# The last stage without TensorE and ScalarE: pairs added by accumulating DMAs, the second norm on VectorE

## The chip, the cores and the metric

The kernel runs on one core of one Trainium2 chip. The time is the device time of one execution in microseconds. A core has TensorE (PE; its weight loads are PEld), VectorE (DVE), ScalarE (ACT), GpSimd (POOL) and SyncE (SP), each with its own queue of instructions, which run side by side and wait for each other by semaphores. A DMA that SP issues is described to the DMA engines by hardware, one that POOL issues by software on POOL; both kinds show in the profile under their issuing queue.

## The reference, cut to what matters

One step of an encoder layer over 1024 prompt tokens and 64 sample tokens, each with 1024 features, all in f32. What counts here is its end:

```python
h = layer_norm(ALPHA * x + attention(x), ln1_g, ln1_b)
# each token goes to two of 32 experts, with a gate each:
y = layer_norm(ALPHA * h + gate0 * expert_a(h) + gate1 * expert_b(h), ln2_g, ln2_b)

def layer_norm(x, g, b):
    mu = mean(x); var = mean((x - mu) ** 2)
    return (x - mu) * rsqrt(var + EPS_LN) * g + b
```

## The kernel before

The kernel works in stages, and tokens lie in nine tiles: t = 0 to 7 are 128 prompt tokens each, t = 8 the 64 sample tokens (`rows_of(t)` is 128 or 64, `NT` is 8). A token is a partition, its 1024 features lie along it. Each engine has its own program, in the order written; `wait_ge` and `need` are its waits, `then_inc` the count at the end of an instruction. `p` is always t modulo 2.

Projections and attention leave their result in `merged`, an SBUF tensor of [128, 9, 1024] values, one slot per tile.

The router stage (664 to 850 us) runs over the nine tiles, on all engines with an offset of up to three tiles (`body3`). TensorE projects a tile of `merged`; VectorE adds the residual, which SP loaded into `xr[p]` (`load_xr`), and normalises it (`layer1`); POOL adds the bias and so writes h over `xr[p]` (L1667, counted by `h_done`). TensorE then transposes h (`hT_of`, `hT_made`) for the router, and ScalarE copies it into the tile's slot of `merged`, which is free by then (`h_copy`, `hm_done`). From that slot SP stores h into `h_d` in DRAM (L540), since the experts gather their rows there. SP loads the residual of tile t + 1 once tile t - 1, which had the same buffer, is transposed and copied (L528, L529).

The expert stage (850 to 1230 us) goes over 32 experts: POOL gathers rows of h, TensorE multiplies, ScalarE and VectorE scale the result by the gate into `y`, and POOL scatters the rows of `y` into `pair_d` in DRAM. This has [2 x 1088, 1024] values: row n is token n's first expert, row 1088 + n its second. The counts `y_s` tell which scatters have landed.

The last stage begins when all scatters have landed (L581, L582), with a buffer `yy[t]` of [128, 2, 1024] values for each tile:

- SP loads both halves of each tile's pair into `yy[t]`, nine DMAs (L586, `f_in[t]`).
- TensorE adds the two halves into PSUM by eight multiplications with the identity matrix a tile (L950, `sum_made`).
- VectorE adds ALPHA times h from `merged` (L1609), takes mean and variance (`bn_stats` L1614 twice, `bn_aggr` L1616, `fstat`).
- POOL works out the inverse root of the variance in two instructions (`rsqrt`, L1637 and L1638), and minus mean times inverse root in two more (L1755, L1756, `frstd`).
- ScalarE scales and shifts the tile by these (L1211, `fnorm`).
- VectorE multiplies by `g2b`, the gains spread over all partitions (`fin_mul`, L1621, `fmul`), one tile behind its statistics.
- POOL adds `b2b`, the biases (L1760, `fin_done`), also one tile behind, and SP stores the tile (L591).

Of the kernel before, what the change touches and what calls it, by code (L numbers as in the profile page):

```python
# [29 lines left out]
P = 128  # L30
# [109 lines left out]
def build(nc, a, out):  # L140
    with ExitStack() as ctx:  # L141
# [26 lines left out]
        for s in range(2):  # L168
# [147 lines left out]
            y_lo y_hi add_done fstat frstd fmul fin_done f_out sum_made sum_read fnorm ln2_in""".split()  # L316
# [35 lines left out]
        def _(sp):  # L352
# [174 lines left out]
            def load_xr(t, p):  # L527
                need(sp, S["hT_made"], t - 1)  # L528
                need(sp, S["hm_done"], t - 1)  # L529
                R = rows_of(t)  # L530
                src = a["x_sample"][0] if R == DEC else a["x_prompt"][0, bass.ds(t * P, P), :]
                sp.dma_start(xr[p][0:R, :], src).then_inc(xr_s[p], 16)

            def body3(t, p):
                if is_tile(t + 1, NT):
                    load_xr(t + 1, 1 - p)
                if is_tile(t, NT):
                    R = rows_of(t)
                    sp.wait_ge(S["hm_done"], t + 1)
                    sp.dma_start(h_d[bass.ds(t * P, R), :], merged[0:R, bass.ds(t, 1), :].rearrange("p a d -> p (a d)")).then_inc(h_st[p], 16)  # L540
# [40 lines left out]
            sp.wait_ge(y_s[0], n * (NE // 2) * 16)  # L581
            sp.wait_ge(y_s[1], n * (NE // 2) * 16)  # L582

            for t in range(NT + 1):
                R = rows_of(t)
                sp.dma_start(yy[t][0:R], pair_d.rearrange("(k n) d -> n k d", k=2)[t * P:t * P + R]).then_inc(f_in[t], 16)  # L586
            for t in range(NT + 1):
# [3 lines left out]
                sp.dma_start(dst, yy[t][0:R, 0, :]).then_inc(S["f_out"], 16)  # L591
# [4 lines left out]
        def _(pe):  # L596
# [347 lines left out]
            for t in range(NT + 1):  # L944
                R, b = rows_of(t), 2 * (t % 4)
                pe.wait_ge(f_in[t], 16)
                need(pe, S["sum_read"], t - 3)
                for half in range(2):
                    for k in range(2):
                        mm = pe.matmul(ps[0:R, b + half, :], const[0:R, C_ID:C_ID + R], yy[t][0:R, k, 512 * half:512 * (half + 1)],  # L950
                                       start=k == 0, stop=k == 1)
                mm.then_inc(S["sum_made"], 1)


        @block.scalar
        def _(act):
# [182 lines left out]
            def h_copy(t, p):  # L1139
# [3 lines left out]
                copy(merged[0:R, bass.ds(t, 1), :].rearrange("p a d -> p (a d)"), xr[p][0:R, :]).then_inc(S["hm_done"], 1)  # L1143
# [63 lines left out]
            act.wait_ge(S["ln2_in"], 32)  # L1207
            for t in range(NT + 1):
                R = rows_of(t)
                act.wait_ge(S["frstd"], 2 * t + 2)  # L1210
                nc.scalar.activation(yy[t][0:R, 1, :], yy[t][0:R, 0, :], ACT.Identity, bias=fve[t][0:R, :],  # L1211
                                     scale=frs[t][0:R, :]).then_inc(S["fnorm"], 1)
# [3 lines left out]
        def _(ve_):  # L1216
# [387 lines left out]
            ve_.wait_ge(S["ln2_in"], 32)  # L1604
# [211 lines left out]
```

## Time and profile before

| what | value |
|---|---|
| three timed executions | 1294.39, 1299.49 and 1302.13 us; median 1299.49 us |
| the profiled execution, by its span from the first to the last instruction | 1295.3 us |
| busy share of the span: PE, PEld, DVE, ACT, POOL | 90%, 61%, 42%, 27%, 15% |
| DMA over the span | 204.02 MB, 158 GB/s |
| DMA issued by SP; by POOL | 185.42 MB; 17.88 MB |
| last scatter landed; last output store issued | 1229.9 us; 1288.33 us |

All views are of the one profiled execution, and their times are microseconds from the start of its span. Busy shares are means over stages with different limits. The change lies in the last 65 us, where TensorE's 90% say nothing; the rows below are therefore cut to that stage, but for those of the router stage that the change also touches and those that serve as prices.

### The profile page before, as it was taken

The numbers are of one execution on the slowest core, as the hardware profiler recorded it, in microseconds if no ns is written. First come the engines' busy times: TensorE is split into PE (matmuls) and PEld (weight loads), VectorE is DVE, ScalarE is ACT, GpSimd is POOL, SyncE is SP. The second block draws the span as 40 slices with busy tenths as digits, with TensorE's granted clock in tenths as the row PEclk, the third lists the DMA queues.
The fourth block names the chain that finished last, engine by engine and source line by source line (L and its number), as shares of the span: only waits on it lengthen the run. The fifth ranks groups of instructions, "written<-read, shape, count | busy, mean of one in ns | idle before, by whom it ended". The sixth has DMA issues, their size and how long they took to land. (4 is left out here: it accounts for less than half of the span.)

```text
span 1295.3 us, 16601 instructions
## 1 busy us (share of the span) xinstructions
PE 1170.6 (90%) x5385; PEld 793.8 (61%) x5385; DVE 549.1 (42%) x1494; ACT 346.3 (27%) x787; POOL 199.5 (15%) x210
## 2 busy tenths in 40 slices
PE   5799999999599999999969999459999999999881
PEld 4588888888287878666648887334444444444330
DVE  2422222222256565788856787712211112221166
ACT  2312222222145454555542221101111111111111
POOL 0100000000061000000012432211111111111147
PEclk9799999999899999999979988679999999999986
DMA  8612222222791313111021111357999998889082
GB/s 274 204 39 87 87 87 86 86 79 70 183 339 41 79 39 100 61 60 61 1 71 50 66 65 52 111 181 272 340 353 339 322 331 304 307 312 320 25 316 98
DMA packets 174089, 204.02 MB, mean 158 GB/s; under 512 B 46032, under 2 KB 143760, under 8 KB 174032
## 3 DMA queue, kind: packets, MB, share of 16 engines
q1 hardware_dynamic: 164240, 185.42, 44.5%
q0 software_dynamic: 9792, 17.88, 3.7%
q8 instruction: 31, 0.51, 0.2%
q14 instruction: 26, 0.21, 0.1%
HBM read 171.75 MB, written 47.23 MB: 169 GB/s over the span
## 5 line engine op out<-in xcount | busy, mean ns | idle before, releaser
L902 PE MATMUL ps<-wgu,hgT 128*128 128x512 f32 x512 | 226.9, 596 | 1.5 <-DVE hgT L1561 1.5
L745 PE MATMUL ps<-hk,hq 64*128 64x512 f32 (+9 forms) x416 | 156.1, 502 | 8.5 <-DMA hv<-v_d 4.0
L902 PEld LDWEIGHTS ps<-wgu,hgT 128*128 128x128 f32 x512 | 95.4, 191 | 110.3 <-issue 110.3
L629 PE MATMUL ps<-w_in_sb,xT 128*128 128x512 f32 (+2 forms) x360 | 134.2, 373 | 9.5 <-DVE w_in_rest L1290 9.5
L629 PE MATMUL ps<-w_in_sb,xTl 128*128 128x512 f32 (+2 forms) x360 | 128.8, 358 | 0.0
L776 PEld LDWEIGHTS ps<-hv,pT 128*128 128x128 f32 (+2 forms) x936 | 115.3, 190 | 21.1 <-issue 8.8
L629 PE MATMUL ps<-w_in_rest,xT 128*128 128x512 f32 (+2 forms) x360 | 127.8, 355 | 0.0
L1083 ACT ACTIVATE pr<-ps,nmax 128x1024 f32<-128x1024 f32 (+5 forms) x144 | 102.7, 713 | 84.1 <-DVE nmax L1360 69.2
L776 PE MATMUL ps<-hv,pT 128*128 128x64 f32 (+5 forms) x936 | 121.3, 274 | 0.0
L920 PE MATMUL ps<-wdn,hidT 128*128 128x512 f32 x256 | 115.3, 593 | 1.1 <-DVE hidT L1573 1.1
L1360 DVE TENSOR_REDUCE nmax<-ps 128x1 f32<-128x1024 f32 (+5 forms) x144 | 104.3, 726 | 8.6 <-PE ps L745 4.2
L1567 DVE TENSOR_TENSOR hid<-sil,ps 128x256 f32<-128x256 f32 x32 | 13.5, 421 | 206.0 <-ACT sil L1184 206.0
L745 PEld LDWEIGHTS ps<-hk,hq 96*128 96x128 f32 (+3 forms) x416 | 63.8, 184 | 58.0 <-issue 38.6
L629 PEld LDWEIGHTS ps<-w_in_sb,xT 128*128 128x128 f32 x360 | 69.0, 192 | 20.9 <-DVE w_in_rest L1290 10.1
L629 PEld LDWEIGHTS ps<-w_in_rest,xT 128*128 128x128 f32 x360 | 69.2, 192 | 11.7 <-issue 2.2
L920 PEld LDWEIGHTS ps<-wdn,hidT 128*128 128x128 f32 x256 | 46.2, 190 | 47.7 <-issue 46.4
L629 PEld LDWEIGHTS ps<-w_in_sb,xTl 128*128 128x128 f32 x360 | 68.9, 191 | 9.5
L599 PE MATMUL ps<-const,pr 128*128 128x128 f32 (+2 forms) x468 | 71.0, 278 | 2.9 <-DVE pr L1375 2.9
L958 ACT ACTIVATE pT<-ps 128x512 f32<-128x512 f32 (+2 forms) x120 | 53.8, 459 | 72.0 <-PE ps L599 71.9
L1724 POOL DMA_INDIRECT pair_d<-y,tab x32 | 32.3, 1009 | 252.8 <-DVE y L1579 244.2
L1184 ACT ACTIVATE sil<-ps 128x256 f32<-128x256 f32 x32 | 12.3, 384 | 205.9 <-PE ps L902 205.9
L599 PEld LDWEIGHTS ps<-const,pr 128*128 128x128 f32 (+2 forms) x468 | 52.9, 147 | 20.1 <-issue 9.1
(178 smaller groups left out, 1534.1 us busy)
## 6 DMA issues: line engine op xcount, KB each, us to landing
wgu<-in_w_exp_gate SPq DMA_DIRECT2D x32, 1024.0 KB, 7.3
wgu<-in_w_exp_up SPq DMA_DIRECT2D x32, 1024.0 KB, 10.6
wdn<-in_w_exp_down SPq DMA_DIRECT2D x32, 1024.0 KB, 13.6
yy<-pair_d SPq DMA_DIRECT2D x8, 1024.0 KB, 12.5
w_in_raw<-in_w_in SPq DMA_DIRECT2D x3, 2048.0 KB, 10.2
x_in<-in_x_prompt SPq DMA_DIRECT2D x8, 512.0 KB, 3.2
w_raw<-in_w_out SPq DMA_DIRECT2D x1, 4096.0 KB, 14.9
xr<-in_x_prompt SPq DMA_DIRECT2D x8, 512.0 KB, 3.3
```

The lines of the kernel that those rows point to most:

```text
L599: return pe.transpose(ps[0:n, bank, col:col + R], src, const[0:R, C_ID:C_ID + R])
L629: mm = pe.matmul(ps[:, bank, 0:n], x[p][:, k, :].bitcast(F32R), w[:, k, c0:c0 + n].bitcast(F32R), start=k == 0 and i == 0, stop=k == KD - ...
L745: mm = pe.matmul(ps[0:R, 2 * pair + c0 // 512, 0:c1 - c0], hq[a.hp][m * DD:m * DD + width, a.i * P:a.i * P + R], hk[a.hp][m * DD:m * DD + ...
L776: mm = pe.matmul(ps[0:a.rows, 6 + a.p, 0:V], pT[a.p][0:w, b, 0:a.rows], hv[a.hp][0:w, vb, 0:V], start=b == 0, stop=b == a.blocks - 1)
L902: mm = pe.matmul(ps[:, p, :], hgT[p][:, k, :], wgu[w][:, k, :], start=k == 0, stop=k == KD - 1)
L920: mm = pe.matmul(ps[:, 5 + half, :], hidT[p][:, k, :], wdn[s % SLOTS][:, k, 512 * half:512 * (half + 1)], start=k == 0, stop=k == 1)
L958: return nc.scalar.activation(dst, src, ACT.Copy, scale=1.0 if scale is None else scale)
L1083: nc.scalar.activation(pr[a.p][m][0:a.rows, 0:a.keys], sc, ACT.Exp, bias=nmax[pair][0:a.rows, :], accum_out=psums[a.p6][m][0:a.rows, :]).t ...
L1184: nc.scalar.activation(sil[p][:], ps[:, p, 0:FE], ACT.Silu).then_inc(S["silu_done"], 1)
L1360: v.tensor_reduce(nmax[pair][0:a.rows, :], sc[:, 0:a.keys], AX.X, ALU.max, negate=True).then_inc(S["max_done"], 1)
L1567: v.tensor_tensor(hid[p][:], sil[p][:], ps[:, p, FE:2 * FE], ALU.mult).then_inc(S["hid_done"], 1)
L1724: g.indirect_dma_start(pair_d, bass.IndirectOffsetOnAxis(ap=tab[s][:, 1:2], axis=0), y[p][:], None, bounds_check=2 * TOK - 1, oob_is_err=F ...
```

## The change

The pairs are no longer loaded into `yy`. POOL issues DMAs with an accumulate operation, which add the DRAM rows to what lies in SBUF: first the nine first halves of `pair_d` onto the tiles' slots of `merged`, then, tile by tile, once its first half has landed, the second half. `f_in[t]` counts 16 for each half, and VectorE's statistics wait for 32. For this `merged` has to hold ALPHA times h already, so ScalarE's copy in the router stage gets the factor ALPHA, and SP stores h from `xr[p]` instead; a residual may be loaded into `xr[p]` only when the store from it has landed (`h_st[p]`). The normalisation is two VectorE instructions a tile: (sum - mean) * gain into half 0 of `yy[t]`, then that times the inverse root, plus bias, into half 1, which SP stores. POOL keeps the two instructions of the inverse root. TensorE and ScalarE have no part in the last stage.

```diff
             def load_xr(t, p):
+                need(sp, h_st[p], 16 * (t // 2))
+                if not isinstance(t, int):
+                    settle(sp)
                 need(sp, S["hT_made"], t - 1)
                 need(sp, S["hm_done"], t - 1)
...
-                    sp.wait_ge(S["hm_done"], t + 1)
-                    sp.dma_start(h_d[bass.ds(t * P, R), :], merged[0:R, bass.ds(t, 1), :].rearrange("p a d -> p (a d)")).then_inc(h_st[p], 16)
+                    sp.wait_ge(S["h_done"], t + 1)
+                    sp.dma_start(h_d[bass.ds(t * P, R), :], xr[p][0:R, :]).then_inc(h_st[p], 16)
...
-            sp.wait_ge(y_s[0], n * (NE // 2) * 16)
-            sp.wait_ge(y_s[1], n * (NE // 2) * 16)
-
-            for t in range(NT + 1):
-                R = rows_of(t)
-                sp.dma_start(yy[t][0:R], pair_d.rearrange("(k n) d -> n k d", k=2)[t * P:t * P + R]).then_inc(f_in[t], 16)
...
-                sp.dma_start(dst, yy[t][0:R, 0, :]).then_inc(S["f_out"], 16)
+                sp.dma_start(dst, yy[t][0:R, 1, :]).then_inc(S["f_out"], 16)
...
-            for t in range(NT + 1):
-                R, b = rows_of(t), 2 * (t % 4)
-                pe.wait_ge(f_in[t], 16)
-                need(pe, S["sum_read"], t - 3)
...
-                copy(merged[0:R, bass.ds(t, 1), :].rearrange("p a d -> p (a d)"), xr[p][0:R, :]).then_inc(S["hm_done"], 1)
+                copy(merged[0:R, bass.ds(t, 1), :].rearrange("p a d -> p (a d)"), xr[p][0:R, :], ALPHA).then_inc(S["hm_done"], 1)
...
-                nc.scalar.activation(yy[t][0:R, 1, :], yy[t][0:R, 0, :], ACT.Identity, bias=fve[t][0:R, :],
-                                     scale=frs[t][0:R, :]).then_inc(S["fnorm"], 1)
...
             def fin_stats(t):
                 R = rows_of(t)
-                ve_.wait_ge(S["sum_made"], t + 1)
-                b = 2 * (t % 4)
-                v.scalar_tensor_tensor(out=yy[t][0:R, 0, :], in0=merged[0:R, t, :], scalar=ALPHA,
-                                       in1=ps[0:R, b:b + 2, :].rearrange("p b c -> p (b c)"),
-                                       op0=ALU.mult, op1=ALU.add).then_inc(S["sum_read"], 1)
-                ve_.wait_ge(S["sum_read"], t + 1)
+                ve_.wait_ge(f_in[t], 32)
                 for half in range(2):
-                    ch.inc(v.bn_stats(fst[t][0:R, half, :], yy[t][0:R, 0, 512 * half:512 * (half + 1)]))
+                    ch.inc(v.bn_stats(fst[t][0:R, half, :], merged[0:R, t, 512 * half:512 * (half + 1)]))
                 ch.wait()
                 v.bn_aggr(fmv[t][0:R, :], fst[t][0:R].rearrange("p a b -> p (a b)")).then_inc(S["fstat"], 1)
 
-            def fin_mul(t):
-                R = rows_of(t)
-                ve_.wait_ge(S["fnorm"], t + 1)
-                v.tensor_tensor(yy[t][0:R, 1, :], yy[t][0:R, 1, :], g2b[0:R, :], ALU.mult).then_inc(S["fmul"], 1)
+            def fin_scale(t):
+                R = rows_of(t)
+                ve_.wait_ge(S["fstat"], t + 1)
+                v.scalar_tensor_tensor(out=yy[t][0:R, 0, :], in0=merged[0:R, t, :], scalar=fmv[t][0:R, 0:1],
+                                       in1=g2b[0:R, :], op0=ALU.subtract, op1=ALU.mult).then_inc(S["fmul"], 1)
+
+            def fin_shift(t):
+                R = rows_of(t)
+                ve_.wait_ge(S["frstd"], t + 1)
+                ve_.wait_ge(S["fmul"], t + 1)
+                v.scalar_tensor_tensor(out=yy[t][0:R, 1, :], in0=yy[t][0:R, 0, :], scalar=frs[t][0:R, :],
+                                       in1=b2b[0:R, :], op0=ALU.mult, op1=ALU.add).then_inc(S["fin_done"], 1)
...
             for t in range(NT + 2):
                 if t <= NT:
                     fin_stats(t)
+                    fin_scale(t)
                 if t >= 1:
-                    fin_mul(t - 1)
+                    fin_shift(t - 1)
...
-                    ch(g.tensor_tensor(fve[t][0:R, :], fmv[t][0:R, 0:1], frs[t][0:R, :], ALU.mult))
-                    g.tensor_scalar(fve[t][0:R, :], fve[t][0:R, :], -1.0, None, ALU.mult).then_inc(S["frstd"], 1)
-                if t >= 1:
-                    R, u = rows_of(t - 1), t - 1
-                    po.wait_ge(S["fmul"], t)
-                    g.tensor_tensor(yy[u][0:R, 0, :], yy[u][0:R, 1, :], b2b[0:R, :], ALU.add).then_inc(S["fin_done"], 1)
+            def add_pair(t, k):
+                R = rows_of(t)
+                settle(po)
+                g.dma_start(merged[0:R, t, :], pair_d[k * TOK + t * P:k * TOK + t * P + R, :], accum_op=ALU.add).then_inc(f_in[t], 16)
+
+            po.wait_ge(y_s[0], n * (NE // 2) * 16)
+            po.wait_ge(y_s[1], n * (NE // 2) * 16)
+            po.wait_ge(S["hm_done"], NT + 1)
+            for t in range(NT + 1):
+                add_pair(t, 0)
+            for t in range(NT + 1):
+                po.wait_ge(f_in[t], 16)
+                add_pair(t, 1)
+
+            for t in range(NT + 1):
+                R = rows_of(t)
+                po.wait_ge(S["fstat"], t + 1)
+                rsqrt(frs[t][0:R, :], fmv[t][0:R, 1:2], fve[t][0:R, :], R, 1, 1.0, EPS_LN).then_inc(S["frstd"], 1)
```

## Rows read from the trace of the kernel before

**Rows 1.** The chain of waits from the last scatter on: start us, us, what.

```profile
core 0 of [0], span 1295.3 us
by line: POOL yy L1760 18.2%; issue 14.1%; PE ps L950 13.3%; POOL fve L1637 12.1%; DMA yy<-pair_d 7.8%; POOL frs L1638 6.7%; DMA pair_d<-y,tab 3.7%; POOLq L141 3.4%; POOL fve L1756 2.6%; POOL fve L1755 2.3%; DVE fst L1614 1.9%; DVE yy L1609
...
1227.33 2.58 DMA pair_d<-y,tab
...
1229.97 5.39 DMA yy<-pair_d
...
```

**Rows 2.** Single instructions of the last stage: start us, us, engine, line, operation, idle before.

```profile
...
1241.27 1.22 DVE L1609 SCALAR_TENSOR_TENSOR yy<-merged,ps 128x1024 f32<-128x1024 f32 x1 [14.79 <-PE ps L950]
...
1244.25 0.19 POOL L1637 TENSOR_SCALAR fve<-fmv 128x1 f32<-128x1 f32 x1 [15.96 <-issue]
...
1247.34 1.17 DVE L1621 TENSOR_TENSOR yy<-yy,g2b 128x1024 f32<-128x1024 f32 x1
...
1256.88 1.05 POOL L1637 TENSOR_SCALAR fve<-fmv 128x1 f32<-128x1 f32 x1
...
1257.81 1.21 DVE L1609 SCALAR_TENSOR_TENSOR yy<-merged,ps 128x1024 f32<-128x1024 f32 x1
...
1259.05 1.29 DVE L1614 BATCH_NORM_STATS2 fst<-yy 128x6 f32<-128x512 f32 x2
1259.12 2.36 POOL L1760 TENSOR_TENSOR yy<-yy,b2b 128x1024 f32<-128x1024 f32 x1
...
1260.37 0.21 DVE L1616 BATCH_NORM_AGGREGATE fmv<-fst 128x2 f32<-128x12 f32 x1
1260.50 2.06 DVE L1621 TENSOR_TENSOR yy<-yy,g2b 128x1024 f32<-128x1024 f32 x1
...
1261.56 1.05 POOL L1637 TENSOR_SCALAR fve<-fmv 128x1 f32<-128x1 f32 x1
...
1288.33 0.53 SPq L591 DMA_DIRECT2D out_y_sample<-yy  x1
```

**Rows 3.** Windows over the loads of the pairs; DMA share and GB/s last.

```profile
...
core 0: us, PE busy (x) PEld busy (x) DVE busy (x) ACT busy (x) POOL busy (x), PEclk, DMA share, GB/s
...
1235.00:1250.00 15.00, 14.60 (x29) 6.41 (x30) 7.97 (x11) 1.41 (x2) 3.33 (x9) 0.85 1.03 412
1250.00:1257.00 7.00, 7.00 (x18) 3.16 (x17) 6.90 (x9) 2.31 (x2) 6.58 (x7) 1.00 0.95 287
...
```

**Rows 4.** The last stage by line: busy us, mean ns, idle before.

```profile
...
L950 PE MATMUL ps<-yy,const 128*128 128x512 f32 (+1 forms) x72 | 33.4, 625 | 9.9 <-DMA yy<-pair_d 9.9
...
L1211 ACT ACTIVATE yy<-yy,fve,frs 128x1024 f32<-128x1024 f32 (+1 forms) x9 | 11.2, 1241 | 46.2 <-POOL fve L1756 46.2
...
L1638 POOL TENSOR_TENSOR frs<-fve,const 128x1 f32<-128x1 f32 (+1 forms) x9 | 5.1, 567 | 0.8
...
```

**Rows 5.** DMA issues of the whole kernel: KB each, median us to landing.

```profile
...
xr<-in_x_prompt SPq DMA_DIRECT2D x8, 512.0 KB, 3.3
h_d<-merged SPq DMA_DIRECT2D x8, 512.0 KB, 2.6
...
```

**Rows 6.** Two indirect transfers issued by POOL in the router stage, single instructions.

```profile
...
726.08 1.24 POOL L1676 DMA_INDIRECT list_d<-entry,row  x1 [3.09 <-issue]
727.63 0.97 POOL L1676 DMA_INDIRECT list_d<-entry,row  x1 [0.30 <-issue]
...
```

**Rows 7.** Single instructions of the router stage, POOL, SP and ScalarE.

```profile
...
693.52 2.40 POOL L1667 TENSOR_TENSOR xr<-r,b1b 128x1024 f32<-128x1024 f32 x1 [2.19 <-DVE r L1466]
...
697.04 0.35 SPq L540 DMA_DIRECT2D h_d<-merged  x1
...
699.75 0.33 SPq L532 DMA_DIRECT2D xr<-in_x_prompt  x1
...
789.71 1.07 ACT L958 ACTIVATE merged<-xr 128x1024 f32<-128x1024 f32 x1 [5.66 <-POOL xr L1667]
...
```

**Rows 8.** VectorE by line and form: the same two-tile instruction in the attention stage.

```profile
...
L1375 DVE SCALAR_TENSOR_TENSOR pr<-pr,mixc,pr 128x1024 f32<-128x1024 f32 x4 | 5.1, 1285 | 0.1
...
```

More of the change, by code:

```diff
@@ L315, in build @@
             hg_zero hgT_made hgT_copied gu_made silu_done hid_done hidT_made hidT_copied dn_made
-            y_lo y_hi add_done fstat frstd fmul fin_done f_out sum_made sum_read fnorm ln2_in""".split()
+            y_lo y_hi add_done fstat frstd fmul fin_done f_out fnorm ln2_in""".split()
         S = {n: sem(n) for n in names}
@@ L942, in _ @@
             down(E - 1, TABS - 1)
-            for t in range(NT + 1):
-                R, b = rows_of(t), 2 * (t % 4)
-                pe.wait_ge(f_in[t], 16)
-                need(pe, S["sum_read"], t - 3)
[L948 to L952, printed above, removed]
         @block.scalar
@@ L1206, in _ @@
             y_copy(n * NE - 1, TABS - 1)
-            act.wait_ge(S["ln2_in"], 32)
-            for t in range(NT + 1):
-                R = rows_of(t)
-                act.wait_ge(S["frstd"], 2 * t + 2)
-                nc.scalar.activation(yy[t][0:R, 1, :], yy[t][0:R, 0, :], ACT.Identity, bias=fve[t][0:R, :],
-                                     scale=frs[t][0:R, :]).then_inc(S["fnorm"], 1)
         @block.vector
@@ L1602, in _ @@
             y_copy(E - 1, TABS - 1)
-            ve_.wait_ge(S["ln2_in"], 32)
             def fin_stats(t):
                 R = rows_of(t)
-                ve_.wait_ge(S["sum_made"], t + 1)
-                b = 2 * (t % 4)
-                v.scalar_tensor_tensor(out=yy[t][0:R, 0, :], in0=merged[0:R, t, :], scalar=ALPHA,
-                                       in1=ps[0:R, b:b + 2, :].rearrange("p b c -> p (b c)"),
-                                       op0=ALU.mult, op1=ALU.add).then_inc(S["sum_read"], 1)
-                ve_.wait_ge(S["sum_read"], t + 1)
+                ve_.wait_ge(f_in[t], 32)
                 for half in range(2):
-                    ch.inc(v.bn_stats(fst[t][0:R, half, :], yy[t][0:R, 0, 512 * half:512 * (half + 1)]))
+                    ch.inc(v.bn_stats(fst[t][0:R, half, :], merged[0:R, t, 512 * half:512 * (half + 1)]))
                 ch.wait()
                 v.bn_aggr(fmv[t][0:R, :], fst[t][0:R].rearrange("p a b -> p (a b)")).then_inc(S["fstat"], 1)
-            def fin_mul(t):
+            def fin_scale(t):
                 R = rows_of(t)
-                ve_.wait_ge(S["fnorm"], t + 1)
-                v.tensor_tensor(yy[t][0:R, 1, :], yy[t][0:R, 1, :], g2b[0:R, :], ALU.mult).then_inc(S["fmul"], 1)
+                ve_.wait_ge(S["fstat"], t + 1)
[7 more added lines that the diff above has]
+                                       in1=b2b[0:R, :], op0=ALU.mult, op1=ALU.add).then_inc(S["fin_done"], 1)
+            ve_.wait_ge(S["ln2_in"], 32)
             for t in range(NT + 2):
@@ L1744, in _ @@
                 scatter(n * NE - k, TABS - k)
-            po.wait_ge(S["ln2_in"], 32)
-            for t in range(NT + 2):
-                if t <= NT:
-                    R = rows_of(t)
-                    po.wait_ge(S["fstat"], t + 1)
-                    g_ = rsqrt(frs[t][0:R, :], fmv[t][0:R, 1:2], fve[t][0:R, :], R, 1, 1.0, EPS_LN)
-                    g_.then_inc(S["frstd"], 1)
-                    po.wait_ge(S["frstd"], 2 * t + 1)
-                    ch(g.tensor_tensor(fve[t][0:R, :], fmv[t][0:R, 0:1], frs[t][0:R, :], ALU.mult))
-                    g.tensor_scalar(fve[t][0:R, :], fve[t][0:R, :], -1.0, None, ALU.mult).then_inc(S["frstd"], 1)
-                if t >= 1:
-                    R, u = rows_of(t - 1), t - 1
-                    po.wait_ge(S["fmul"], t)
-                    g.tensor_tensor(yy[u][0:R, 0, :], yy[u][0:R, 1, :], b2b[0:R, :], ALU.add).then_inc(S["fin_done"], 1)
+            def add_pair(t, k):
[14 more added lines that the diff above has]
+                rsqrt(frs[t][0:R, :], fmv[t][0:R, 1:2], fve[t][0:R, :], R, 1, 1.0, EPS_LN).then_inc(S["frstd"], 1)
 def const_table():
```

## The prediction, made before the result was known

> **What bounds the kernel now.** I read the page's slices and the windows of the end first, then the chain of waits, then the last stage's instructions by line, and last the single instructions of one tile. The change sits almost wholly behind the last scatter of expert rows, which lands at 1229.9 us [rows 1]. From there to the end of the span at 1295.3 us lie 65.4 us, and the reader is to see three pieces in them.
>
> The head: the first pair tile is loaded (issued at 1229.97, landed after 5.39 us), TensorE adds its two halves, and VectorE starts the first tile at 1241.27 us [rows 1, 2]. That is 11.3 us after the first load was issued. Behind it the other loads run on: the 16 DMA engines are full (share 1.03) at 412 GB/s, and all nine have landed by about 1257 us [rows 3].
>
> The body: nine tiles at a fixed pace. POOL's L1637 starts at 1256.88 and again at 1261.56 us, so a tile takes 4.68 us [rows 2]. In the chain this is nearly all POOL [rows 1]: the two steps of the inverse root, two more small ones, and the full-width add of L1760 at 2.36 us. VectorE is pulled into it. Its L1621 takes 1.17 us alone but 2.06 us in the body: it starts at 1260.50, POOL's add runs from 1259.12 to 1261.48, and L1621 ends 1.1 us after that add. POOL's small L1637, 0.19 us alone, then takes 1.05 us and ends with L1621 [rows 2]. So an instruction of either engine that reads two full tiles of SBUF makes the other's wait for it.
>
> The tail: VectorE starts the first tile at 1241.27, nine paces of 4.68 us end at 1283.4, and the last output store is issued at 1288.33 us [rows 2]. From there to 1295.3 us come its landing and the closing of the program, 7.0 us that the change leaves alone.
>
> TensorE (33.4 us) and ScalarE (11.2 us) are busy in this stage [rows 4], but after the head neither ends a wait in the chain. What counts is when VectorE can begin its first tile, what a tile then costs on VectorE and POOL, and the tail.
>
> **Part 1: the head, where the pairs are added.** The nine loads and 72 matmuls go. In their place POOL issues nine adding transfers of 512 KB for the first halves, then for each tile waits until the first has landed and issues the second. VectorE may begin tile 0 only when its second transfer has landed, and that one stands in the queue behind all nine first ones: it is the tenth of eighteen.
>
> No row shows an adding transfer. From below, it costs what a plain one does when the engines are full: 524,288 bytes at 412 GB/s are 1.27 us [rows 3]. From above, it runs with no overlap: a 512 KB load landing by itself takes 3.3 us, and if its store must follow, 2.6 us more, 5.9 us together [rows 5]. I take twice the full-rate row, 2.54 us: every 4 KB row has now to be fetched from DRAM and its old content from SBUF too, and the engines were already full with one fetch. This lies nearer to the full-rate row than to the lone ones, as eighteen transfers stand in one queue.
>
> The Trainium skill (Collectives: The Full Stack, section "The bandwidth ceiling: the fold count and why AG ≠ RS ≠ AR") says that an adding transfer emits two reads for each write on the same ring, and gives 62.28 against 32.35 GB/s for copying and adding, a factor of 1.93. An estimate by that page is 1.27 x 1.93 = 2.45 us a transfer, 0.9 us less over the ten than my value.
>
> Issuing costs POOL 0.97 to 1.24 us with 0.30 us between two, by its indirect transfers [rows 6]; from below I take 0.33 us as SP's issues show [rows 7]. Eighteen at 1.3 us are 23 us; the transfers are 18 x 2.54 = 46 us long, so issuing hides beneath them, up to 2.5 us each. POOL's wait for a first half costs nothing either: eight others stand in the queue while it lasts. Behind these waits on POOL stand only the inverse roots.
>
> A lone load has 3.3 - 1.3 = 2.0 us besides its bytes, and POOL's issue is some 0.7 us longer than SP's. So tile 0 is ready at 1229.97 + 2.7 + 10 x 2.54 = 1258.1 us, against 1241.27 us now: **16.8 us later**.
>
> **Part 2: a tile on VectorE.** The add of residual and pair (L1609, 1.21 us) goes, as do ScalarE's scaling and POOL's two small steps and its 2.36 us add. VectorE does two statistics (1.29 us), their merge (0.21 us), and two instructions that each read two full tiles of SBUF. The nearest row of that form, L1375 on 128x1024, has 1.285 us [rows 8]; the bound below is L1609 with one of its inputs in PSUM, 1.21 us. With four gaps of 0.03 us, as between the instructions of one tile [rows 2], that is 1.29 + 0.21 + 2 x 1.285 + 0.12 = 4.19 us (4.04 at the lower bound).
>
> POOL keeps the inverse root: 0.19 us and 0.57 us [rows 2, 4]. By the lock seen above its first step waits out the scaling of the same tile, slips in ahead of the next VectorE instruction and pushes that one by some 0.19 us; its second step runs beneath the statistics of the next tile. Bounds are 0 and 0.76 us a tile; I take 0.19, so 4.38 us a tile and 39.4 us for nine, **2.7 us less** than the 42.1 us now. Transfers deliver a tile each 2.54 us, so they are never awaited again; at more than 4.4 us a transfer they would set the pace instead.
>
> **Part 3: the tail.** Now it is 1288.33 - 1283.4 = 4.9 us, as the last tile still goes through ScalarE, VectorE and POOL. After the change the last shift waits only for POOL's second step (0.57 us and the hand-over, some 0.75 us): **4.2 us less**.
>
> **Part 4: the edits in the router stage.** The multiplication by ALPHA goes into ScalarE's copy, which is the same ACTIVATE with another constant: nothing, bounded by the 1.07 us that it takes [rows 7], and cover is POOL and VectorE, which are late there. The h store now leaves from xr once POOL's add is done, about 1.1 us earlier, and loading xr for the tile after next waits for that store to land. The tightest place is the first: POOL's add ends at 695.92 us, the store would land some 2.7 us later, 698.6 us [rows 5], and the load leaves at 699.75 us, kept until then by TensorE's transposes, which need the same add [rows 7]. That is 1 us of cover; a store later than that would push a load that lands 3.3 us after its issue and is read only once the next tile's projection is done. Behind the waiting load on SP stands only the next tile's h store, which waits for a later add anyway. Nothing either way.
>
> **The sum.** +16.8 - 2.7 - 4.2 = +9.9 us: the last store is issued at 1298.2 us and the span is 1305.2 us. The profiled execution, by its span, lies 4.2 us under the median of the three runs, inside their spread; carried over to the median, 1299.5 + 9.9 = 1309 us. One execution against another can't tell less than about 0.5%, 6.5 us, from no change.
>
> **The rivals.**
> A. Adding is as quick as copying (1.27 us): the fetch from SBUF goes beside that from DRAM. For it speaks that the 412 GB/s may be a limit of DRAM alone; against it that share 1.03 shows the DMA engines themselves full. Then POOL's issuing sets the head: the tenth issue at 1229.97 + 9 x 1.3 = 1241.7, landed 4.0 us later at 1245.7 us. POOL is free for the roots only after eighteen issues, 1253.4 us, which makes VectorE wait some 2.8 us at its first shift (1251.5 against 1254.3). The end is 1245.7 + 2.8 + 39.4 + 0.75 = 1288.7, +0.3 us: 1300 us, not slower. This is the case on the other side; it decides as soon as a transfer takes less than 2.2 us (+6.5 us at that point). With issues of 0.33 us and VectorE at its lower bound besides, the first tile is ready at 1245.4 and the end, 9 x 4.04 + 0.75 us on, is 1282.5: -5.8 us, 1294 us, about the most that can be won.
> B. Little overlap: the read, the add and the write of a row hold an engine one after another, so that a transfer takes 3.3 us or more. For it speaks that the destination is read and written in the same transfer, which none of the rows does. At 3.3 us the head ends at 1265.7 and the sum is +17.5 us: 1317 us. Above 4.4 us the eighteen set the end: at 5.9 us the last tile is ready at 1338.9, +55 us with its 4 us of VectorE, 1354 us.
> C. The lock costs its upper bound, as POOL's both steps push VectorE: 9 x 0.57 = 5.1 us on top, 1314 us. In the body now POOL's short steps are the ones that wait, which speaks against it.
>
> **How the numbers follow.** The forecast (2.2 to 3 us a transfer) has 0.46, A with all below 2.2 us 0.28, B 0.22 (a third of it above 4 us), C 0.04. The forecast's own range is 1306 to 1314 us. A gives the low end, 1296 us, between its two sums; B up to 4 us a transfer gives 1324 us. Faster by over 0.5% needs all of A at its best and a little more: 0.06. Within 0.5%: the rest of A and a little of the forecast, 0.27. Slower: 0.67.
>
> **What would show it.** In the trace after: VectorE's first statistics of the last stage near 1258 us; the DMA share full from 1231 to some 1277 us while the bytes moved in it stand at about half of 412 GB/s (or at 412 if destination reads are counted); from the second tile on, statistics starting 4.4 us apart with no wait on a transfer; the scale and shift at 1.2 to 1.3 us, POOL's L1637 near 1 us; the last store 0.75 us later than the last tile's scaling and the shift before it. First statistics before 1250 us would prove A, a wait for a transfer at each tile the upper part of B, and a shift of 2 us C. A router stage that ends later than before would prove part 4 wrong.

## The result, and the profile after

The changed kernel takes 1307.85 us, the median of 18 runs (1297.43 to 1319.88), against 1298.93 us for the kernel before in as many runs (1292.41 to 1308.38). The ratio is 1.0057 with a 95% interval of 1.0035 to 1.0079. In microseconds that is 7.4 more, 4.6 to 10.3. Two of the 18 runs of the changed kernel, 1319.70 and 1319.88 us, are in the slow state, over 1.5% above its fastest run, and count in the median but not in the ratio (the two medians lie 8.9 us apart). The profiled execution has a span of 1306.4 us and its own device time is 1308.2 us.

The page of the profile after: the span, the busy time of the engines (us, share, instructions), and two DMA queues (packets, MB, the time of their packets as a share of 16 engines' span).

```profile
span 1306.4 us, 16457 instructions
...
PE 1139.8 (87%) x5313; PEld 781.8 (60%) x5313; DVE 543.6 (42%) x1494; ACT 335.1 (26%) x778; POOL 200.1 (15%) x201
...
q1 hardware_dynamic: 161920, 176.51, 42.5%
q0 software_dynamic: 12256, 26.80, 7.2%
...
```

TensorE's 5385 matmuls have become 5313: the 72 of the last stage are gone. With them go 5.9 us of the head, from the landing of the first load (1229.97 + 5.39 us, [rows 1]) to VectorE's first instruction at 1241.27 [rows 2]; what takes their place costs more. POOL's queue (q0) moves 8.92 MB more and SP's 8.91 MB less. These are the pairs. The count gives each added row once, although its old content is read as well.

Windows over the last stage: the waiting for the first tile, the rest of the transfers with the first outputs, and the end. The last three numbers are TensorE's granted clock, the DMA share and GB/s.

```profile
...
1240.00:1262.00 22.00, 0.00 (x0) 0.00 (x0) 0.00 (x0) 0.00 (x0) 9.84 (x12) 0.50 1.06 201
1262.00:1277.00 15.00, 0.00 (x0) 0.00 (x0) 13.70 (x19) 0.00 (x0) 8.51 (x8) 0.50 1.06 227
1277.00:1299.00 22.00, 0.00 (x0) 0.00 (x0) 21.21 (x27) 0.00 (x0) 14.35 (x11) 0.50 0.59 195
...
```

In the first window the DMA engines are as full as they were in [rows 3], yet move 201 GB/s, not 412. No engine computes while they do.

Single instructions of the last stage after (start us, us, engine, line, operation, idle before):

```profile
...
1230.76 0.96 POOL L1709 DMA_INDIRECT pair_d<-y,tab  x1 [4.06 <-DVE y L1560]
1233.95 9.90 POOL L1734 DMA_DIRECT2D merged<-pair_d  x11 [2.22 <-issue]
1245.34 0.87 POOL L1734 DMA_DIRECT2D merged<-pair_d  x1 [1.49 <-DMA merged<-pair_d]
1247.87 0.85 POOL L1734 DMA_DIRECT2D merged<-pair_d  x1 [1.66 <-DMA merged<-pair_d]
1250.33 0.87 POOL L1734 DMA_DIRECT2D merged<-pair_d  x1 [1.61 <-DMA merged<-pair_d]
...
1258.63 0.85 POOL L1734 DMA_DIRECT2D merged<-pair_d  x1 [2.48 <-DMA merged<-pair_d]
1260.99 0.83 POOL L1734 DMA_DIRECT2D merged<-pair_d  x1 [1.51 <-DMA merged<-pair_d]
1263.02 1.29 DVE L1589 BATCH_NORM_STATS2 fst<-merged 128x6 f32<-128x512 f32 x2 [33.10 <-DMA merged<-pair_d]
...
1269.74 1.28 DVE L1589 BATCH_NORM_STATS2 fst<-merged 128x6 f32<-128x512 f32 x2
...
1271.30 1.28 DVE L1596 SCALAR_TENSOR_TENSOR yy<-merged,fmv,g2b 128x1024 f32<-128x1024 f32 x1
1271.46 1.17 POOL L1622 TENSOR_SCALAR fve<-fmv 128x1 f32<-128x1 f32 x1 [1.23 <-DVE fmv L1591]
1272.50 1.28 DVE L1603 SCALAR_TENSOR_TENSOR yy<-yy,frs,b2b 128x1024 f32<-128x1024 f32 x1
1272.71 1.47 POOL L1623 TENSOR_TENSOR frs<-fve,const 128x1 f32<-128x1 f32 x1
1273.69 1.28 DVE L1589 BATCH_NORM_STATS2 fst<-merged 128x6 f32<-128x512 f32 x2
...
1297.93 1.28 DVE L1603 SCALAR_TENSOR_TENSOR yy<-yy,frs,b2b 64x1024 f32<-64x1024 f32 x1 [0.44 <-POOL frs L1623]
1299.24 0.54 SPq L588 DMA_DIRECT2D out_y_sample<-yy  x1
```

From POOL's first transfer (1233.95) to VectorE's first statistics (1263.02) are 29.1 us; the answering rows of before are 1229.97 in [rows 1] and 1241.27 in [rows 2], 11.3 us. From 1245.34 on each second half is issued when its first half has landed, and these issues step by 2.53 and 2.46 us: that is one adding transfer of 512 KB. Over four such steps, to 1255.29, the mean is 2.49 us, the figure used below. The last two steps are irregular: 3.34 us to 1258.63 and 2.36 us to 1260.99, although the second of them is the landing of the sample tile's half, which has only 64 rows. Why is not shown. After the first tile's statistics a tile goes by every 3.95 us (statistics at 1269.74 and 1273.69), where it was 4.68 us in [rows 2]. POOL's add of 2.36 us is gone, and the two small steps of the root that it keeps take 1.17 and 1.47 us, where they took 0.19 and 0.57 us alone [rows 2, 4]: they are the ones that wait.

The chain of waits after, from the last scatter on:

```profile
...
1230.76 0.96 DMA pair_d<-y,tab
...
1240.14 22.78 DMA merged<-pair_d
...
1263.02 1.30 DVE fst L1589 x2
...
1272.50 1.28 DVE yy L1603
...
```

After the last scatter the chain has POOL's first issues (left out above), then one piece of 22.78 us in which only transfers run, then VectorE; before, it was POOL [rows 1].

To compare stages whose starts differ, I count from the issue of the last expert scatter to the issue of the last output store: 1230.76 to 1299.24 is 68.48 us after, and 1227.33 to 1288.33 is 61.00 us before [rows 1, 2]. The last stage thus costs 7.5 us, which is what the runs show. The spans of the two profiled executions differ by 11.1 us; 3.4 us of that are there already at the last scatter and are taken up under the first experiment.

### The profile page after: what moved, and what is told of

Same layout as the page of the kernel before. It is cut to its first block and busy times, and to the rows that moved or that the text cites. A ratio compares the mean times of both kernels' runs of the same rounds, so it can differ in the third digit from the quotient of the medians.

```text
span 1306.4 us, 16457 instructions
## 1 busy us (share of the span) xinstructions
PE 1139.8 (87%) x5313; PEld 781.8 (60%) x5313; DVE 543.6 (42%) x1494; ACT 335.1 (26%) x778; POOL 200.1 (15%) x201
## 5 line engine op out<-in xcount | busy, mean ns | idle before, releaser
L626 PEld LDWEIGHTS ps<-w_in_sb,xT 128*128 128x128 f32 x360 | 69.0, 192 | 21.0 <-DVE w_in_rest L1271 10.3
L1171 ACT ACTIVATE sil<-ps 128x256 f32<-128x256 f32 x32 | 12.3, 384 | 205.8 <-PE ps L899 205.8
```

The lines of the kernel that those rows point to most:

```text
L626: mm = pe.matmul(ps[:, bank, 0:n], x[p][:, k, :].bitcast(F32R), w[:, k, c0:c0 + n].bitcast(F32R), start=k == 0 and i == 0, stop=k == KD - ...
```

## The experiments

The same two intervals are given for each: from the last scatter's issue to the last store's issue (61.0 before, 68.5 after), and from the first transfer of the stage to VectorE's first work on a tile (11.3 before, 29.1 after). Both are of one profiled execution; the ratio, with its interval, is of the timed runs, and for small differences the two need not agree.

**The router-stage edits alone.** The kernel before, with

```diff
             def load_xr(t, p):
+                need(sp, h_st[p], 16 * (t // 2))
...
-                    sp.wait_ge(S["hm_done"], t + 1)
-                    sp.dma_start(h_d[bass.ds(t * P, R), :], merged[0:R, bass.ds(t, 1), :].rearrange("p a d -> p (a d)")).then_inc(h_st[p], 16)
+                    sp.wait_ge(S["h_done"], t + 1)
+                    sp.dma_start(h_d[bass.ds(t * P, R), :], xr[p][0:R, :]).then_inc(h_st[p], 16)
...
-                copy(merged[0:R, bass.ds(t, 1), :].rearrange("p a d -> p (a d)"), xr[p][0:R, :]).then_inc(S["hm_done"], 1)
+                copy(merged[0:R, bass.ds(t, 1), :].rearrange("p a d -> p (a d)"), xr[p][0:R, :], ALPHA).then_inc(S["hm_done"], 1)
...
-                v.scalar_tensor_tensor(out=yy[t][0:R, 0, :], in0=merged[0:R, t, :], scalar=ALPHA,
+                v.scalar_tensor_tensor(out=yy[t][0:R, 0, :], in0=merged[0:R, t, :], scalar=1.0,
```

> The kernel before with the router-stage edits alone: h is stored from xr, the load of xr waits for that store, ScalarE's copy multiplies by ALPHA, and VectorE's add in the last stage uses the factor 1 instead of ALPHA. Theory (part 4 of the prediction): these cost nothing, and the 3.4 us by which the router stage of the profiled run of after is longer are TensorE's granted clock, which differs from run to run: ratio to before 1.000, within 0.997 to 1.003, and no wait of SP on a store's landing in the router stage. Rival: the new wait or the store from xr makes the router stage longer by 3 us: ratio 1.002 to 1.003 and above, and the wait is seen on SP.

Measured: ratio 1.002 (0.9993 to 1.0047), last stage 61.2 us. What SP waits for in the router stage (us in total, times, longest us):

```profile
...
SPq L535 <- PE ps L602: 22.4, 4, 6.1
SPq L137 <- PE ps L602: 21.2, 3, 9.0
...
SPq L344 <- DMA h_d<-xr: 8.5, 4, 2.1
...
```

The ratio lies in the theory's range and also at the lower edge of the rival's (1.002), so it does not decide. One expectation missed: SP does wait for stores to land (the last row), four times in the loop, at most 2.1 us. But behind it SP still waits for TensorE's transposes, at each of the seven loads in the loop (43.6 us in the first two rows together, 42.9 us in before), so no load leaves later for the stores. As to the router stage's length, from POOL's first root of the stage to its first gather of expert rows: 184.1 us in before, 186.9 us in this kernel, 187.2 us in after, and in the later kernels, which all have the same router stage, 180.0, 187.0, 180.4, 179.9, 187.0, 180.0 and 184.5 us. The kernel without the edits lies in the middle of those with them. The interval would still allow up to 0.5%, so that the edits cost nothing is supported, not shown to the last microsecond. What is shown is that this stage's length differs by up to 7 us between executions with the same code for it, twice the 3.4 us by which after came later to its last scatter. The theory that these 3.4 us are TensorE's clock is not shown. The stretch that differs most, in which TensorE is busy throughout, takes 15.0 us in before at a granted clock of 1.00 (the upper level, 2.4 GHz) and 16.6 us in after at a mean of 0.96, which alone would make 15.6 us; another takes 7.0 us at 0.82 and 8.1 us at 0.86. So their cause stays open.

**Plain copies from POOL's queue.** The changed kernel, with

```diff
-                g.dma_start(merged[0:R, t, :], pair_d[k * TOK + t * P:k * TOK + t * P + R, :], accum_op=ALU.add).then_inc(f_in[t], 16)
+                g.dma_start(merged[0:R, t, :], pair_d[k * TOK + t * P:k * TOK + t * P + R, :]).then_inc(f_in[t], 16)
```

> The changed kernel with plain copies in place of the adding transfers, from the same queue, in the same order and with the same waits; the residual and the first halves are thereby left out of the sum. Theory: an adding transfer moves at 206 to 210 GB/s because each row is fetched twice; a plain one from POOL's queue then moves at about 410 GB/s, 1.27 us, the first tile is ready some 16 us after the first issue instead of 29 us, and the time falls by 11 to 13 us against the changed kernel, to about 0.996 of before. Rival: what POOL's software describes is slow whatever it does, a plain transfer also takes 2.5 us: the head stays at 29 us and the time at 1.006 of before.

Measured: first work after 16.0 us, last stage 55.4 us (13.1 us less than after); ratio to before 0.9985 (0.9956 to 1.0014). POOL's issues (columns as above):

```profile
...
1240.00 5.42 POOL L1734 DMA_DIRECT2D merged<-pair_d  x10 [2.22 <-issue]
...
1247.22 0.54 POOL L1734 DMA_DIRECT2D merged<-pair_d  x1 [0.85 <-DMA merged<-pair_d]
1248.51 0.54 POOL L1734 DMA_DIRECT2D merged<-pair_d  x1 [0.75 <-DMA merged<-pair_d]
1249.80 0.54 POOL L1734 DMA_DIRECT2D merged<-pair_d  x1 [0.75 <-DMA merged<-pair_d]
1251.08 0.54 POOL L1734 DMA_DIRECT2D merged<-pair_d  x1 [0.74 <-DMA merged<-pair_d]
...
```

POOL's queue on the page (packets, MB, share):

```profile
...
q0 software_dynamic: 12256, 26.80, 5.5%
...
```

The steps are 1.29, 1.29 and 1.28 us, and the window over the transfers (DMA share and GB/s last) shows 375 GB/s:

```profile
...
1242.00:1256.00 14.00, 0.00 (x0) 0.00 (x0) 0.00 (x0) 0.00 (x0) 7.70 (x15) 0.50 1.02 375
...
```

So POOL's queue is not slow by itself; the adding is what doubles a transfer, 2.49 against 1.285 us, a factor of 1.94. The packets and bytes of its queue are the same in both kernels, and only their time falls, from 7.2% to 5.5% of the span: an adding transfer has not more packets, but longer ones. The ratio expected, 0.996, lies inside the interval. This kernel is also rival A of the prediction made real: there a transfer as quick as a copy was to give +0.3 us, and its last stage is 5.6 us shorter than before's, near the -5.8 us of that rival's best case, since VectorE's tile is cheaper than forecast and POOL's issues are quicker. The runs show 1.9 us less, between 5.7 less and 1.8 more, so that it is faster than before is not shown.

**The second half three tiles behind the first.** In place of nine first halves and then nine second ones:

```diff
-            for t in range(NT + 1):
-                add_pair(t, 0)
-            for t in range(NT + 1):
-                po.wait_ge(f_in[t], 16)
-                add_pair(t, 1)
+            for t in range(NT + 1 + LAG):
+                if t <= NT:
+                    add_pair(t, 0)
+                if t >= LAG:
+                    po.wait_ge(f_in[t - LAG], 16)
+                    add_pair(t - LAG, 1)
```

> The changed kernel with the second half of a tile issued three tiles behind its first half, instead of after all nine first halves. Theory (the tenth of eighteen sets the head): the first tile's second half is now the fifth transfer, so VectorE starts 2.7 + 5 x 2.54 = 15.4 us after the first issue instead of 29 us; then tiles come every 5.1 us, VectorE waits for each, and the last is ready 48.4 us after the first issue, the last store some 5 us later, 53.4 us against 65.3 us: 11 to 12 us less than the changed kernel, some 4 us less than before, ratio to before 0.996 to 0.998. Rival: the head is set by something else than the place in the queue (the waiting for the first halves to land, the descriptors), and it stays near 29 us: ratio 1.005.

Measured: first work after 15.9 us, as the theory has it, and yet ratio 1.0141 (1.011 to 1.0172), last stage 75.4 us. The waits of this kernel (us in total, times, longest us):

```profile
...
POOL merged L1735 <- DMA merged<-pair_d: 24.6, 9, 4.8
DVE fst L1590 <- DMA merged<-pair_d: 22.1, 2, 19.9
DVE yy L1604 <- POOL frs L1624: 18.2, 2, 17.8
...
```

The expectation overlooked what the prediction had named: the roots stand behind the adds on POOL. With this order the last add waits for a first half that leaves late, so POOL reaches its first root only after all of them, VectorE stands 17.8 us before its first shift, and the early start is lost. In the change as made, the same order is harmless because the first halves are all out early. It shows that the place in the queue sets the head, and that an early head is worth nothing while the next thing a tile needs is behind later tiles' waits.

**Two tiles added by VectorE.** On top of the lag of three, tiles 0 and 1 are loaded plainly by SP into `yy`, and

```diff
+                if t < SPLIT:
+                    ve_.wait_ge(f_in[t], 16)
...
+                    for k in range(2):
+                        ch(v.tensor_tensor(merged[:, t, :], merged[:, t, :], yy[t][:, k, :], ALU.add))
```

> As the kernel with the lag of three, but the pairs of the first two tiles are loaded plainly by SP and added by VectorE in two instructions a tile; the other seven go by adding transfers. Theory: VectorE starts about 7 us after the first issue (5.4 us in before, with POOL's transfers now beside it), adds for 2 x 2.5 us, then 9 x 3.95 us of norm: last store some 48 to 49 us after the first issue; transfers 4 x 1.27 + 14 x 2.54 + 2.7 + 5 = 48.4 us: 9 to 10 us less than before, ratio 0.992 to 0.994. Rival: SP's loads and POOL's transfers slow each other so that the first tile comes as late as with the lag of three (15 us): then VectorE's 41 us end at 56 us, ratio 0.998 to 1.000.

Measured: first work after 5.5 us, but ratio 1.0041 (1.0013 to 1.0069), last stage 67.8 us. It has the same stop: VectorE waits 16.4 us for POOL's first root. Theory and rival both missed it.

**A lag of two, and the roots between the adds.** The root of tile t now stands behind the second half of tile t + 2:

```diff
+            for t in range(0, NT + 1 + LAG + 2):
+                if t <= NT:
+                    add_pair(t, 0)
+                if 0 <= t - LAG <= NT:
+                    po.wait_ge(f_in[t - LAG], 16)
+                    add_pair(t - LAG, 1)
+                if t - LAG - 2 >= 0:
+                    root(t - LAG - 2)
```

> The changed kernel with the second half of a tile issued two tiles behind its first half, and POOL's inverse root of tile t placed behind the second half of tile t + 2, no longer behind all eighteen adds. Theory (with a lag of three VectorE began 15.9 us after the first issue, but then stood for 17.8 us before its first shift, as the roots stand behind POOL's waits for landings): with the roots between, that stop goes; VectorE starts at 2.7 + 4 x 2.54 = 12.9 us, tiles come every 5.1 us, the last transfer is done some 45 us after the first issue and the last store follows at 53 to 54 us, against 58.4 us in before and 65.3 us in the changed kernel: ratio to before 0.996 to 0.998. Rival: POOL's waits for statistics now hold up its adds, the queue of the DMA engines runs empty between (DMA share below full), and the last store comes at 60 us or later: ratio 1.002 or above.

Measured: first work after 14.7 us, where 12.9 were expected; ratio 1.001 (0.9983 to 1.0037), last stage 65.5 us; from the first transfer to the last store 62.3 us, where 53 to 54 were expected and the rival had 60 or more. The stop is gone (VectorE's wait for a root is 0.4 us). The time is the rival's, but not its cause, a queue that runs empty, and the theory does not have what is there instead either. The starts of the statistics, with the waits before them:

```profile
...
1240.87 1.29 DVE L1590 BATCH_NORM_STATS2 fst<-merged 128x6 f32<-128x512 f32 x2 [18.74 <-DMA merged<-pair_d]
...
1245.81 1.29 DVE L1590 BATCH_NORM_STATS2 fst<-merged 128x6 f32<-128x512 f32 x2 [2.09 <-DMA merged<-pair_d]
...
1250.75 1.29 DVE L1590 BATCH_NORM_STATS2 fst<-merged 128x6 f32<-128x512 f32 x2 [0.89 <-DMA merged<-pair_d]
...
1256.76 1.29 DVE L1590 BATCH_NORM_STATS2 fst<-merged 128x6 f32<-128x512 f32 x2 [1.97 <-DMA merged<-pair_d]
...
1263.38 1.28 DVE L1590 BATCH_NORM_STATS2 fst<-merged 128x6 f32<-128x512 f32 x2 [2.56 <-DMA merged<-pair_d]
...
1269.69 1.29 DVE L1590 BATCH_NORM_STATS2 fst<-merged 128x6 f32<-128x512 f32 x2 [2.27 <-DMA merged<-pair_d]
...
```

and two windows, before and after the first output store is issued at 1249.88 us:

```profile
...
1228.00:1246.00 18.00, 0.00 (x0) 0.00 (x0) 2.97 (x5) 0.00 (x0) 8.61 (x11) 0.50 1.03 198
1250.00:1275.00 25.00, 0.00 (x0) 0.00 (x0) 16.17 (x21) 0.00 (x0) 17.69 (x17) 0.50 1.05 247
...
```

Tiles come every 4.94 us at first, two adding transfers each, and from the first store on every 6.0 to 6.6 us. The DMA engines are full in both windows. An output store is a plain transfer of 512 KB, and 4.94 + 1.28 is 6.2 us; three tiles take 18.9 us (1250.75 to 1269.69), and three times the sum is 18.7 us. So the stores take their turns on the engines that still have adds to do. This is argued from the sum and the full engines; no kernel without the stores was run. In the changed kernel the stores, from 1269.85 us on, run beside the last adds too, but VectorE, at 3.95 us a tile, is by then behind the second halves, at 2.49 us each, and waits for none after the first tile. There this cost was hidden.

**The same with two tiles added by VectorE.** The two edits together.

> The first two tiles loaded plainly by SP and added by VectorE, seven tiles by adding transfers with a lag of two, and POOL's inverse roots between the adds. Theory: VectorE starts 5.5 us after the first issue as with the lag of three, waits for its second tile until about 12.7 us, and is then no longer stopped for the roots; the transfers take 2.7 + 4 x 1.27 + 14 x 2.54 = 42 us and the last store follows at 48 to 50 us, against 58.4 us in before: 8 to 10 us less, ratio 0.992 to 0.995. Rival: the queue runs empty while POOL waits for statistics: the last store at 56 us or later, ratio 0.998 or above.

Measured: ratio 0.9997 (0.997 to 1.0024), last stage 58.4 us, 2.6 us less than before; from first transfer to last store 55.7 us, where 48 to 50 were expected and 56 was the rival's bound. The theory missed: the ratio is the rival's (0.998 or above), and that this kernel is faster than before is not shown. But the rival's empty queue is not the cause, as the DMA share is 1.06 from 1253 to 1275 us, from the first store on. In that time VectorE waits four times for adds, 6.8 us together and about the size of the miss, as in the kernel above where stores stand among the adds.

**The norm alone.** SP loads the pairs, TensorE adds them as before, and

```diff
+                    ve_.wait_ge(S["sum_made"], t + 1 - BYV)
...
+                    v.scalar_tensor_tensor(out=merged[0:R, t, :], in0=merged[0:R, t, :], scalar=1.0,
+                                           in1=ps[0:R, b:b + 2, :].rearrange("p b c -> p (b c)"),
+                                           op0=ALU.mult, op1=ALU.add).then_inc(S["sum_read"], 1)
...
-            for t in range(NT + 1):
-                add_pair(t, 0)
...
-                add_pair(t, 1)
```

> One part of the change alone: the pairs are loaded by SP and added by TensorE as in the kernel before, VectorE adds them to merged, and only the norm is the changed kernel's two VectorE instructions, with ScalarE out of it and POOL at the root. Theory: the head stays at 11.3 us; a tile is 1.21 us longer on VectorE than in the changed kernel, 3.95 + 1.25 = 5.2 us, as against 4.68 us in before, and the tail is 0.5 us as against 5 us: 11.3 + 9 x 5.2 + 0.5 = 58.6 us to the last store, 58.4 us in before: ratio 0.999 to 1.002; what the adding transfers save on VectorE is then these 1.25 us a tile. Rival: VectorE's reading of PSUM or the chain of its writes to merged costs more, 5.6 us a tile or above: 62 us and ratio 1.003 or above.

Measured: ratio 1.0007 (0.9978 to 1.0036), last stage 61.5 us, first transfer to last store 58.8 us. VectorE's adds of PSUM to merged, the first instruction of a tile, for three tiles in a row:

```profile
...
1255.47 1.21 DVE L1613 SCALAR_TENSOR_TENSOR merged<-merged,ps 128x1024 f32<-128x1024 f32 x1
...
1260.68 1.21 DVE L1613 SCALAR_TENSOR_TENSOR merged<-merged,ps 128x1024 f32<-128x1024 f32 x1
...
1265.90 1.21 DVE L1613 SCALAR_TENSOR_TENSOR merged<-merged,ps 128x1024 f32<-128x1024 f32 x1
...
```

A tile takes 5.21 us (1255.47 to 1260.68 to 1265.90). The half of the change that moves the norm to VectorE is thus worth nothing by itself: a tile is 0.5 us longer than in before, and the tail gives that back. What the adding transfers contribute is 5.21 - 3.95 = 1.26 us a tile, 11.3 us over nine, for a head that is nearly 18 us longer.

**Plain loads first, adds last.** The first six tiles by SP's loads, tile 0 added by VectorE and 1 to 5 by TensorE; only the last three by adding transfers:

```diff
+            for t in range(BYT):
+                R = rows_of(t)
+                sp.dma_start(yy[t][0:R], pair_d.rearrange("(k n) d -> n k d", k=2)[t * P:t * P + R]).then_inc(f_in[t], 16)
...
+            po.wait_ge(f_in[BYT - 3], 16)
+            for t in range(BYT, NT + 1):
+                add_pair(t, 0)
+            root(0)
+            root(1)
+            for t in range(BYT, NT + 1):
+                po.wait_ge(f_in[t], 16)
+                add_pair(t, 1)
+            for t in range(2, NT + 1):
+                root(t)
```

> The first six tiles' pairs come by SP's plain loads (tile 0 added by VectorE, tiles 1 to 5 by TensorE into PSUM as in before, with VectorE adding PSUM to merged), only the last three by adding transfers, issued when the fourth tile is loaded; norm as in the changed kernel, roots of tiles 0 and 1 ahead of the second adds. Theory: VectorE starts 5.5 us after the first load is issued and is the bound: 5.5 + 6.4 + 5 x 5.2 + 3 x 3.95 + 0.5 = 50 us to the last store against 58.4 us in before, as the transfers (15 us of loads, 14 us of adds, 9 us of stores) stay below it: 7 to 9 us less, ratio 0.993 to 0.996. Rival: TensorE at the half clock, or adds and stores on the same DMA engines, hold VectorE up as in the kernels before this one, and the last store comes at 55 us or later: ratio 0.998 or above.

Measured: 1292.27 us, ratio 0.9938 (0.9915 to 0.9961): faster than both kernels. Single instructions of the stage:

```profile
...
1224.00 0.96 POOL L1740 DMA_INDIRECT pair_d<-y,tab  x1 [4.06 <-DVE y L1577]
1226.64 3.45 SPq L590 DMA_DIRECT2D yy<-pair_d  x6
1231.99 2.49 DVE L1609 TENSOR_TENSOR merged<-merged,yy 128x1024 f32<-128x1024 f32 x2 [8.84 <-DMA yy<-pair_d]
...
1240.89 1.22 DVE L1613 SCALAR_TENSOR_TENSOR merged<-merged,ps 128x1024 f32<-128x1024 f32 x1 [3.52 <-PE ps L954]
...
1246.11 1.22 DVE L1613 SCALAR_TENSOR_TENSOR merged<-merged,ps 128x1024 f32<-128x1024 f32 x1
...
1266.96 1.28 DVE L1620 BATCH_NORM_STATS2 fst<-merged 128x6 f32<-128x512 f32 x2
...
1270.91 1.28 DVE L1620 BATCH_NORM_STATS2 fst<-merged 128x6 f32<-128x512 f32 x2
...
1280.64 0.54 SPq L595 DMA_DIRECT2D out_y_sample<-yy  x1
```

VectorE begins 5.4 us after the first load. Its second tile waits 3.5 us for TensorE; after that it waits for no transfer, 5.2 us a tile while it adds PSUM itself and 3.95 us for the last three tiles. From first load to last store are 54.0 us, where 50 were expected and 55 was the rival's bound; the missing 4 us are nearly all that one wait (3.5 us). TensorE, idle for 12.3 us, begins the second tile at 1234.48 us, when its load has landed, and until 1238 us its granted clock is 0.50, the lower level (1.2 GHz): this much of the rival was there. Two things are mixed in this kernel. By the rows, the three tiles that come by adds save 3 x 1.26 = 3.8 us of the 4.9 us by which its last stage (56.6 us) is shorter than that of the norm alone (61.5 us); the other 1.1 us come at the start, where the add of PSUM for the second tile begins 14.25 us after the first load, and 15.35 us after it there. The last stage is 4.4 us shorter than in before, but the runs show 8.1 us (5.1 to 11.1). In the two profiled executions 3.3 us more lie ahead of the last scatter (1224.00 against 1227.33), but the router stage alone, with the same code, took 180.0 us here and up to 187.2 us in other kernels. Whether the kernel gains anything ahead of the last stage stays open.

## Why the prediction came out as it did

The sum was +9.9 us and the runs show +7.4 (4.6 to 10.3); 1309 us was forecast and 1307.85 us measured. The terms, against the profile after:

- **The head, +16.8 us.** Measured +17.8 (29.1 against 11.3 us). The mechanism is the one named: the tenth of eighteen transfers, each at twice the full-rate row. A transfer took 2.49 us against 2.54, and what comes on top of the ten was 4.2 us, not the 2.7 us taken. Three kernels bear out count times rate: the plain copies from the same queue have a head of 16.0 us (ten at 1.285), the lag of three 15.9 us (the fifth transfer) and the lag of two 14.7 us (the fourth). What comes on top is 3.2, 3.4 and 4.8 us in these, so it is no constant. The Trainium skill (Collectives: The Full Stack, section "The bandwidth ceiling: the fold count and why AG ≠ RS ≠ AR") has a factor of 1.93 between copying and adding in a ring of four ranks, which it puts down to two reads for each write. This trace agrees with the factor, for a transfer from DRAM to SBUF on one core: 2.49 over 1.285 us is 1.94. That it is the second read and not the addition itself that costs the time was not tried: the counted bytes don't tell the two apart.
- **A start that was not priced, +0.55 us.** POOL's first transfer leaves 3.19 us after the issue of the last scatter (1230.76 to 1233.95), where SP's first load left 2.64 us after it (1227.33 to 1229.97, [rows 1]).
- **The body, -2.7 us.** This step failed in its size: it should have been -6.6. A tile takes 3.95 us, not 4.38, and nine times 0.43 are 3.9 us. Two parts were wrong. The lock was to push a VectorE instruction by 0.19 us a tile, but both VectorE instructions keep 1.28 us beside POOL's steps; only POOL waits (1.17 and 1.47 us in place of the 0.19 and 0.57 of [rows 2, 4]). And of the four gaps of 0.03 us only two are there: where an instruction needs nothing of the one before it, it starts some 0.08 us before that one's end (shift at 1272.50, statistics at 1273.69).
- **The tail, -4.2 us.** Measured: VectorE waits 0.44 us for the last root, and from 1263.02 nine tiles of 3.95 us end at 1298.6, 0.66 us before the last store's issue, where 0.75 was taken.
- **The router stage, 0 us.** Its hidden wait is there and hidden, as the first experiment shows. The sign that was to prove this part wrong, a router stage that ends later, did appear (187.2 against 184.1 us), but it is no sign, as the stage varies by more than that with the same code.
- **Issues on POOL, hidden.** They are hidden, but at 1.3 us each they were mis-sized: the adding ones go out every 0.9 us (9.90 us for eleven) and plain ones every 0.54 us (5.42 us for ten). In the forecast nothing hangs on it. In rival A it set the head, and so that rival's time was too long; with the cheaper tile besides, its last stage comes out 5.6 us shorter than before's in the profile, instead of +0.3.

So 17.8 + 0.55 - 6.6 - 4.2 make 7.5 us, and with 0.2 us more after the last store the span is 7.7 us longer from the last scatter on. That 1309 lies so near to 1307.85 is in part luck: the body's gain was put 3.9 us too low, the head and the start 1.5 us too low, and the median of before itself moved by 0.6 us. Against the 7.5 us of the profiles the sum of 9.9 is 2.4 us too high: 3.9 us from the body, less 1.5 us from the head and the start.

## What to carry to other kernels

In these kernels an adding DMA held the DMA engines for about two copies, so it pays where those engines have time to spare and not where a stage begins by waiting for them: put the copies first and the adds on what is needed last, as the last experiment does. The wait that ends a head is the place in the queue times the price of an entry, and 3.2 to 4.8 us on top here, so before moving a sum to the queue, count what stands ahead of the first tile's last piece. And when the order on one queue is changed, look at what else that engine owes to the same tile, and at what other transfers will then meet on the same engines.

## What the runs showed of the hardware that was not expected

- Between VectorE's instructions that read two full tiles, POOL's one-column steps get through without lengthening any of them: 1.28 us each beside POOL's waiting, as in the row without POOL [rows 8]. A full-width add on POOL did lengthen VectorE's, from 1.17 to 2.06 us [rows 2].
- POOL's own issue of a plain 128-row transfer took 0.54 us and of an adding one 0.83 to 0.9 us, where its indirect ones take 0.97 to 1.24 us [rows 6].
- Output stores beside adding transfers stretched the time between two tiles from 4.94 us to 6.0 to 6.6 us, about the price of one more plain transfer.
